# Retention in a hybrid decoder step: state products per head pair, scores from 64-row operands

**Profiler page.** How to read it: one execution, slowest core, us unless ns; L and a number is a source line. 1 busy time by engine, 2 the same in 40 slices (tenths; PEclk the granted TensorE clock), 3 DMA queues, 4 the chain that set the end, 5 groups by cost and what they waited for, 6 DMA issues and landing times. The chain is left out here.

```text
span 983.7 us, 15654 instructions
## 1 busy us (share of the span) xinstructions
PE 926.9 (94%) x5293; PEld 705.9 (72%) x5293; DVE 504.9 (51%) x1079; ACT 314.3 (32%) x699; POOL 191.3 (19%) x235
## 2 busy tenths in 40 slices
PE   7999989999999989999879998999999998999998
PEld 6676769998878777778579775666666665667784
DVE  4774253346344665450156357776666754564522
ACT  4222031223132334242110255555655553311100
POOL 1222222333102221110053102111011012343000
PEclk8999999999999999999979869999999999999999
DMA  7305811000621021312495410000000006788631
GB/s 263 132 17 117 213 42 46 2 1 1 233 115 49 22 65 47 106 43 94 114 207 154 104 47 22 22 22 22 1 22 1 22 18 219 225 224 294 207 103 48
DMA packets 90894, 91.13 MB, mean 93 GB/s; under 512 B 27630, under 2 KB 69534, under 8 KB 90454
## 3 DMA queue, kind: packets, MB, share of 16 engines
q1 hardware_dynamic: 70402, 71.60, 24.1%
q10 hardware_dynamic: 16700, 9.36, 3.5%
q0 software_dynamic: 3712, 9.17, 3.2%
HBM read 75.51 MB, written 23.49 MB: 101 GB/s over the span
## 5 line engine op out<-in xcount | busy, mean ns | idle before, releaser
L887 PE MATMUL ps<-w_high,x_high 128*128 128x512 f32 (+1 forms) x520 | 204.6, 393 | 2.3 <-DVE w_low L618 2.3
L889 PE MATMUL ps<-w_high,x_low 128*128 128x512 f32 (+1 forms) x520 | 199.8, 384 | 0.0
L888 PE MATMUL ps<-w_low,x_high 128*128 128x512 f32 (+1 forms) x520 | 199.3, 383 | 0.0
L887 PEld LDWEIGHTS ps<-w_high,x_high 128*128 128x128 f32 x520 | 98.1, 189 | 33.9 <-issue 12.9
L889 PEld LDWEIGHTS ps<-w_high,x_low 128*128 128x128 f32 x520 | 97.7, 188 | 20.9
L888 PEld LDWEIGHTS ps<-w_low,x_high 128*128 128x128 f32 x520 | 98.0, 188 | 18.9
L1718 PE MATMUL ps<-k_high,q_stack 128*128 128x512 f32 (+3 forms) x192 | 77.3, 406 | 12.1 <-DVE a_stats L1603 11.9
L399 POOL TENSOR_TENSOR stats<-stats,small 128x8 f32<-128x8 f32 (+3 forms) x35 | 41.7, 1190 | 213.9 <-DVE stats L670 159.3
L1718 PEld LDWEIGHTS ps<-k_high,q_stack 128*128 128x128 f32 x192 | 38.4, 200 | 53.2 <-DVE a_stats L1603 27.9
L1760 PE MATMUL ps<-weights_turned,v_nat 128*64 128x512 f32 x264 | 71.4, 622 | 0.0
L1719 PE MATMUL ps<-k_low,q_stack 128*128 128x512 f32 (+3 forms) x192 | 66.6, 354 | 0.0
(11 more groups left out here) (340 smaller groups left out, 1597.9 us busy)
## 6 DMA issues: line engine op xcount, KB each, us to landing
w_raw<-in_w_in SPq DMA_DIRECT2D x48, 256.0 KB, 4.4
tmp_skew<-tmp_table SPq DMA_DIRECT2D x8, 576.0 KB
bias_full<-tmp_skew SPq DMA_DIRECT2D x8, 512.0 KB, 5.0
w_out_raw<-in_w_out SPq DMA_DIRECT2D x16, 256.0 KB, 4.7
y_rows_in<-tmp_y SPq DMA_DIRECT2D x8, 512.0 KB, 4.5
x_rows<-in_x_prompt SPq DMA_DIRECT2D x8, 512.0 KB, 5.6
out_y_prompt<-out_rows SPq DMA_DIRECT2D x8, 512.0 KB, 5.4
x_tile<-in_x_prompt SPq DMA_DIRECT2D x6, 512.0 KB, 3.9
```

The lines of the kernel that those rows point to most:

```text
L887: nc.tensor.matmul(out, s.xh[:, k, rows], s.wh[:, k, 0:w], start=(k == 0), stop=False)
L888: nc.tensor.matmul(out, s.xh[:, k, rows], s.wl[:, k, 0:w], start=False, stop=False)
L889: ins = nc.tensor.matmul(out, s.xl[:, k, rows], s.wh[:, k, 0:w], start=False, stop=(k == KT - 1))
```

**Timings so far.**

- time, median of 3 runs: 987.76 us (985.49 to 988.01)
- span of the profiled execution: 983.7 us
- mean granted TensorE clock, whole span: 0.970
- granted clock from 140.0 to 243.2 us (retention): 1.00
- TensorE matmuls busy, whole span: 926.9 us (94%)
- TensorE busy from 140.0 to 243.2 us: 100.36 of 103.20 us
- VectorE, ScalarE, GpSimd busy there: 42.78, 26.04, 35.98 us

**Reference program.**

```python
def retention_chunk(state, q, k, v):
    ...
    scores = jnp.einsum('bihd,bjhd->bhij', q, k) * decay[None]
    o = jnp.einsum('bhij,bjhv->bihv', scores, v)
    o = o + jnp.einsum('bihd,bhdv->bihv', q, state) * q_decay[None, :, :, None]
    new_state = state * jnp.exp(c * log_g)[None, :, None, None] \
        + jnp.einsum('bjhd,bjhv->bhdv', k * k_decay[None, :, :, None], v)
    return o, new_state

def retention_prompt(q, k, v):
    ...
    state0 = jnp.zeros((b, RET_HEADS, RET_KDIM, RET_VDIM), q.dtype)
    final, o = lax.scan(step, state0, (to_chunks(q), to_chunks(k), to_chunks(v)))
```

**Modification.** The keys are copied whole, in one copy, to a tile of four slots, and `ktz` with its zero fill goes. A score product takes the 64 rows of its head from `kt` and `qt`; the even head's rows are 0 to 63 and the odd head's 64 to 127, and the two alternate, each writing its own PSUM bank. In the output, one product of 128 columns per head pair multiplies the scaled queries by both heads' states, and each head's score product then adds to its half. Chunk 0, whose state is zero, has no product with the state.

```diff
-    ktz = m.put("kt_zeroed", [P, H, P])
+    kt = m.put("kt", [P, 4, P])
...
-                            nc.gpsimd.memset(ktz[:], 0.0).then_inc(state_set, 1)
...
                         nc.scalar.activation(qt[:], view(s.ps[:, 3, :], [P, 4], [1, P]), ACT.Copy).then_inc(r_qt, 1)
-                        for e in range(2):
-                            at = slice(HD * e, HD * e + HD)
-                            nc.scalar.activation(ktz[at, e:H:2, :], view(s.ps[at, 4, :], [P, 4], [1, P]), ACT.Copy).then_inc(r_qt, 1)
+                        nc.scalar.activation(kt[:], view(s.ps[:, 4, :], [P, 4], [1, P]), ACT.Copy).then_inc(r_qt, 1)
...
-                for e in range(2):
-                    for j in range(4):
-                        last = nc.tensor.matmul(s.ps[:, 5 + e, P * j:P * j + P], ktz[:, 2 * j + e, :], qt[:, j, :], start=True, stop=True)
-                    last.then_inc(r_scored, 1)
+                for j in range(4):
+                    for e in range(2):
+                        at = slice(HD * e, HD * e + HD)
+                        last = nc.tensor.matmul(s.ps[:, 5 + e, P * j:P * j + P], kt[at, j, :], qt[at, j, :], start=True, stop=True)
+                        if j == 3:
+                            last.then_inc(r_scored, 1)
...
-                for h in range(H):
-                    out = s.ps[:, 7, HD * h:HD * h + HD]
-                    nc.tensor.matmul(out, scd[:, h, :], vr[:, c % 2, HD * h:HD * h + HD], start=True, stop=False)
-                    last = nc.tensor.matmul(out, qdt[:, c % 2, h // 2, :], state[:, h, :], start=False, stop=True)
+                for j in range(4):
+                    if c:
+                        nc.tensor.matmul(s.ps[:, 7, P * j:P * j + P], qdt[:, c % 2, j, :], state[:, 2 * j:2 * j + 2, :].rearrange("p e d -> p (e d)"),
+                                         start=True, stop=False)
+                    for h in (2 * j, 2 * j + 1):
+                        last = nc.tensor.matmul(s.ps[:, 7, HD * h:HD * h + HD], scd[:, h, :], vr[:, c % 2, HD * h:HD * h + HD],
+                                                start=(c == 0), stop=(c == 0 or h % 2 == 1))
                 last.then_inc(r_out, 1)
```

More of the change, by code:

```diff
@@ L418, in _ @@
                                 pool.wait_ge(rot_added, 2 * NT)
-                                pool.wait_ge(state_set, 4)
+                                pool.wait_ge(state_set, 3)
                             else:
@@ L817, in _ @@
                             dve.wait_ge(r_out, t - 1)
-                        dve.wait_ge(r_qt, 3 * t + 1)
+                        dve.wait_ge(r_qt, 2 * t + 1)
                         nc.vector.tensor_tensor(qdt[:, t % 2, :, :], view(s.ps[:, 3, :], [P, 4], [1, P]), qdec[:], ALU.mult).then_inc(r_qdt, 1)
@@ L906, in turn_ret @@
                     pe.wait_ge(r_qdt, t)
-                    pe.wait_ge(r_qt, 3 * t)
+                    pe.wait_ge(r_qt, 2 * t)
                 for bank, src in ((3, s.qr), (4, s.kr)):
@@ L913, in score @@
             def score(t):
-                pe.wait_ge(r_qt, 3 * (t + 1))
+                pe.wait_ge(r_qt, 2 * (t + 1))
                 if t >= 1:
@@ L917, in score @@
                 else:
-                    pe.wait_ge(state_set, 4)
+                    pe.wait_ge(state_set, 3)
                     pe.wait_ge(parts_kept, KIND.index("vr"))
```

**Outcome.** The edit saved 1.2% of the run time.

The kernel with the change took 973.1 us (median of four runs, 971.95 to 977.05), the kernel before 986.62 us (four runs, 983.75 to 988.01): ratio 0.9879, 95% interval 0.9853 to 0.9905. The change makes the kernel 1.2% faster, and the whole interval lies under 1. The time is inside the predicted range and 2.8 us under the predicted 975.9 us.

The account below looks back on a forecast made before the run. The prediction took TensorE to bound the stretch of retention woven into the projection. Savings of 8.0 + 3.3 + 0.6 = 11.9 us gave 975.9 us, range 971.5 to 981.0.

Parts of the forecast that it names:

- TensorE bounds the stretch: Retention woven into the projection: TensorE busy nearly always, VectorE waiting 47.4 us, so what TensorE is spared comes off the end.
- A product of 128 columns costs what one of 64 does: Output step: both cost 0.112 us per record, so merging saves 0.89 us in seven chunks, chunk 0 1.79; 8.0 us together.
- The scores gain if the row groups run side by side: Score products: sixteen records remain; fully overlapping row groups would take off 0.83 us per chunk, 6.7 us in all.
- half of the full overlap was taken: Score products: 3.3 us counted of 6.7, since array shape switches may eat some and weight loads may not overlap.
- The single key copy spares the first tile 0.6 us: Key copies: two, 1.20 us together, become one, which shortens the first tile's wait by some 0.6 us.
- The way to the other side: Scores: alternating row groups drain each step, 128 records cost about 0.275 us each, adding 21 us; about 1000 us; slower 0.04.
- The sum: Whole kernel: savings of 8.0 us for outputs, 3.3 for scores and 0.6 for the key copy, 11.9 us in all.

**Why the prediction was right.**

The cause, shown by the runs: TensorE was the bound of the stretch in which retention is woven into the projection, and the change took 12.78 us of its time out of it (101.45 to 88.67 us in the traces; 986.62 to 973.1 us timed). With the merged state products alone the stretch was 7.59 us shorter (979.96 us timed against 985.75), and with the scores from two row groups and the single key copy alone 4.75 us (982.0 us timed). Both parts together gave 12.78.

**TensorE bounds the stretch.** Right. VectorE's wait for the output products was its largest before (47.4 us) and still is (30.4 us), and what TensorE was spared came off the stretch, all but 0.43 us in the run with the merged products alone. A chain ran close behind: in the kernel before, the scores' first load followed the end of the two key copies by 0.05 us in seven of the eight tiles. With the output part alone the chain surfaced in one tile, as a wait of 0.61 us; with the whole change, whose key copy is 0.59 us for 1.20, that wait is gone: in the same tile the copy ends 0.42 us ahead of the load.

**A product of 128 columns costs what one of 64 does.** Right: 0.112 us per record for either in the kernel before, and with the change the output step is 2.68 us for 24 records, again 0.112 us. So the merge gave 0.89 us in seven chunks, and leaving out the products with the zero state gave 1.79 us in chunk 0, 8.0 us as predicted; alone they left 7.6, for the wait named above. The Trainium skill, "TensorE: Matmul & The Clock Gate", section "LDWEIGHTS (loading the stationary operand)", states that a weight load goes by its columns alone, which are 128 in all these records, and gives columns / 1.2 ns, an estimate of 107 ns. The step of 0.112 us from one load to the next agrees with it; a load's own record lasts 0.19 us.

**The scores gain if the row groups run side by side; half of the full overlap was taken.** The mechanism was right and the size a little low: 3.3 us predicted, 4.1 us measured. In tile 0 the scores saved 0.69 us (1.78 to 1.09); in each of the other seven they took 0.75 us less but began 0.26 us later, 0.49 us net; 0.69 + 7 x 0.49 = 4.1 us. The overlap itself was full: the loads start in pairs, 0.11 us from pair to pair, where single ones started 0.11 us apart before. What is given back falls where the array's shape changes. Ahead of the scores there are 0.36 us without any load, where the kernel before has about 0.10; behind them the next load starts 0.2 us later than another pair would. The prediction named the shape change without a price, and none of its rows gave one, so that half came near the measured share (4.1 of the full 6.7 us) is in part luck. Two of its readings were loose. It took 1.67 us for sixteen score records, but that row held fifteen; all sixteen take 1.84 us to the next line. And it concluded that column halves run side by side elsewhere from busy time and mean length alone, which overlapping single products would show too; the trace of the kernel before does bear it out (the first two multiplications of that line start within 0.01 us of each other, at 580.05 us, with 512 columns each). The Trainium skill, "TensorEngine Tiling (Array Packing)", section "Key Properties", says that changing the tiling mode drains the engine and that tiles load and multiply in parallel. The trace fits the first with the gaps of 0.36 and 0.2 us, and the second with the paired starts.

**The pair order is what makes them overlap.** With all products of one row group ahead of the other's, the scores took 1.64 us per tile for 1.09, the stretch 4.28 us more, and the kernel 976.99 us, ratio 0.9917 to the kernel before. A product of 64 rows is not cheaper by itself; loads within one group are 0.11 us apart, as loads of 128 rows are.

**The single key copy spares the first tile 0.6 us.** Right: from its first transpose to the next tile's, tile 0 fell from 4.65 to 3.36 us, by 1.29 us, of which the scores are 0.69 us and the shorter wait 0.60 (1.51 to 0.91).

**The way to the other side**, alternating groups that drain at each step and cost 0.275 us per record, did not happen: there is one gap at the entry and one at the exit of a tile's scores, and none between the products, and the 16 loads last 0.97 us.

**The sum.** The terms predicted were 8.0, 3.3 and 0.6 us, 11.9 in all; measured in the stretch they are 8.0, 4.1 and 0.6, and 12.78 for the whole. Of the 2.8 us by which the time came out under the forecast, 0.9 us is the stretch and 1.1 us the base: the forecast started from 987.76 us, the median of three runs, and a fourth moved it to 986.62. The rest, 0.8 us, is less than the runs differ among themselves (971.95 to 977.05 us).

One point stays open. In the profiled executions the part behind retention took 744.1 us with the change and 739.6 before, at a granted clock of 0.81 for 0.85 in one stretch of it. Three traces of partial versions of the change have 741.2 to 741.8 there, with 0.86, 0.81 and 0.86, so the clock of that stretch alone does not order the times. That the clock varies from trace to trace is seen; whether the change moves it, or the time behind retention, is not.

**What to carry to other kernels.**

Read the price of small products from the step between starts in the trace: where 64 and 128 columns cost the same step, merging two narrow products that share their stationary operand halves their cost. Where a contraction has only half of the rows, copying it compactly and alternating two row groups ran the products in pairs. The full gain came only where the order of the program alternated, and each change of shape cost a gap, so a burst should be long enough to pay for it (here 16 records took 0.75 us less and began 0.26 us later). Each row group wrote its own PSUM bank here; whether it needs to was not tested. Before counting the gain, look at how closely the next chain follows: here a copy ended 0.05 us ahead of its user, and shortening only the other step ran into it.

**What the runs showed of the hardware.**

Two row groups given in blocks still overlapped a little: the second group's loads began while the last three of the first were under way (eight loads in 0.64 us). The change of shape cost a little more ahead of the scores (their first load starts 0.26 us later than before) than behind them (about 0.2 us). In tile 0, where the scores wait for the keys anyway, the entry gap vanished in that wait: the load started 0.05 us after the key copy ended, before and after, and the wait was 0.91 us, 0.60 less than the 1.51 before. In the other tiles the shorter key copy by itself gave nothing that the trace shows.
